# Eight-column sample products interleaved with thirds of projection k-steps in a hybrid decoder step

## The chip, the cores and the metric

One NeuronCore of a Trainium2 chip runs the whole kernel. The metric is device time in microseconds (us) of one execution; the kernel before was run three times, median 2961.64 us. Engines are named as in the profile: PE (TensorE matmul), PEld (its weight loads), DVE (VectorE), ACT (ScalarE), POOL (GpSimd), SP (SyncE, which here only issues DMAs).

## The reference

One inference step of a hybrid decoder on a prompt of 1024 tokens and a sample of 8 sequences with 4 new tokens each (1056 columns in all, cut in three thirds of 352). Layer one is a gated linear recurrence with a convolutional feed-forward part, then one shared projection gives K, V and forget gates, and layer two is forgetting attention with 16 heads of 64, again with a feed-forward part. The change lies in the attention:

```python
s = jnp.einsum("bqhd,bkhd->bhqk", q_blk, k) * scale
s = s + fq_blk[..., :, None] - fk_t[:, :, None, :]
pr = jax.nn.softmax(jnp.where(mask, s, -jnp.inf), axis=-1)
o = jnp.einsum("bhqk,bkhd->bqhd", pr, v)
```

For the prompt, keys and values are the prompt's own. For the sample, each of the 8 sequences has 256 cached rows (two pages of 128) and its new rows behind them, so the last product has one part with cached values, sequence by sequence.

## The kernel before, in words

**Precision.** Every large product is made of three: operands are split in a rounded part (names ending in H) and a rest (ending in L), and H x H, H x L and L x H are added in psum.

**Pairs and slots.** Attention goes over 8 pairs of heads (function `pair(c, t)`, numbered 0 to 7 here in order of time; `over_pairs` runs the middle ones in a loop). A pair has 17 units: unit 0 is the sample, units 1 to 8 and 9 to 16 are the prompt's query blocks of the first and second head, with 8, 1, 7, 2, 6, 3, 5, 4 key blocks of 128 in this order. PE's program is written out by hand in slots v = 0 to 18: the logits of unit v (`logits`, L975 and L978, into S_ps), some k-steps of projection (`project`), the transposes of the probabilities of unit v-1 (`turn`, L999, into T_ps), and the product with the values for unit v-2 (`product`, L1027, into O_ps). All engines do their parts of a unit in the same order: DVE reduces the logits out of psum (L1309) and normalises (L1326, L1328), ACT takes exponentials (L804), copies the transposes (PTH, L816), and DVE makes their rest (PTL, L1334).

**Products of the sample.** `product(0)` stands in slot 2. It makes one product with the new values (VN, L1008) and then, for each of 8 sequences b and 2 pages g, one with cached values (L1014): the cached page of 128 x 128 values (CC) is the stationary operand and 8 columns of probabilities (PTD) move. ACT's PTH copy of unit 1 and SP's loads of the next pair's cached keys wait for its end (semaphore pv_done).

**Projection.** During pair c, PE also projects Q, K and V of pair c+1: three jobs r = 0, 1, 2 of 8 k-steps each, 24 k-steps, none in the last pair. A k-step (`k_step`, L314) is 9 passes: three parts (H x H, H x L, L x H), each over three thirds of 352 columns. `KSTEPS[v]` says how many k-steps slot v does:

```python
KSTEPS = [2, 1, 2] + [1] * 14 + [3, 2]
```

All three jobs accumulate in the same psum slot 0, so the first k-step of a job waits until DVE has copied the job before it out of psum:

```python
if k == 0:
    pe.wait_ge(w_ready, first + 1 + 6 * t)
    pe.wait_ge(acc_read, first + 6 * t)
```

DVE makes these copies (`scaled`, L415) at fixed places of its own program: QS in its slot 5, after the reduction of the logits of unit 5; KS in its slot 13, after that of unit 13; VS at the start of the next pair. POOL multiplies the raw weights of the coming jobs by a gain, ACT and DVE split them in H and L (L296, L305) in slots 1, 7 and 14.

Of the kernel before, what the change touches and what calls it, by code (L numbers as in the profile page):

```python
# [26 lines left out]
P = 128  # L27
D = 1024
KT = D // P
# [34 lines left out]
UNIT_OF = [None] + [(h, i) for h in range(2) for i in BLOCKS]  # L64
SPLIT_SLOTS = [1, 7, 14]

KSTEPS = [2, 1, 2] + [1] * 14 + [3, 2]


def hybrid_step_kernel(nc, ins, outs):  # L70
    ctx = ExitStack()
    with ctx:
# [3 lines left out]
        def at(name, shape, dt, offset):  # L76

            return nc.alloc_sbuf_tensor_at(name, shape, dt, offset=offset)

        def region(floats):  # L80

            o = end[0]
            end[0] = o + (floats * 4 + 31) // 32 * 32
            assert end[0] <= nc.sbuf_usable_end, (end[0], nc.sbuf_usable_end)
            return o
# [8 lines left out]
        XH = at("XH", [P, KT, T], F32R, region(KT * T))  # L94
        XL = at("XL", [P, KT, T], F32R, region(KT * T))
# [209 lines left out]
            nc.vector.tensor_tensor(WL[:, par, 0:n], WR[:, par, 0:n], WH[:, par, 0:n].bitcast(F32),  # L305
                                    ALU.subtract).then_inc(w_ready, 1)

        def k_step(k, slot, wslot, xh, xl, nk, m=P):

            wh = WH[:, wslot, k * m:(k + 1) * m]  # L310
            wl = WL[:, wslot, k * m:(k + 1) * m]
            for w, x, part in ((wh, xh, 0), (wh, xl, 1), (wl, xh, 2)):
                for c in range(3):
                    mm = nc.tensor.matmul(psum[0:m, 3 * slot + c, 0:CH], w, x[:, k, c * CH:(c + 1) * CH],  # L314
                                          start=(k == 0 and part == 0), stop=(k == nk - 1 and part == 2),
                                          skip_group_check=True)
            return mm

        def job(pe, first, per, step, xh, xl, nk=KT, before_k=None, after_k=None, m=P):

            J, par = first + per * step, first % 2
            pe.wait_ge(w_ready, J + 1)
            wait(pe, acc_read, J - 1)
            for k in range(nk):
                if before_k:
                    before_k(k)
                mm = k_step(k, par, par, xh, xl, nk, m)
                if k == nk - 1:
                    mm.then_inc(job_done, 1)
                if after_k:  # L330
                    after_k(k)
# [519 lines left out]
        def _(pe):  # L851
# [69 lines left out]
            def pair(c, t):  # L921
                u0, last = UNITS * c + 2 * UNITS * t, c == NHP - 1
                steps = [] if last else [(r, k) for r in range(3) for k in range(KT)]

                def project():

                    if not steps:
                        return
                    r, k = steps.pop(0)
                    first = J_QKV + 3 * (c + 1) + r  # L930
                    if k == 0:
                        pe.wait_ge(w_ready, first + 1 + 6 * t)
                        pe.wait_ge(acc_read, first + 6 * t)
                    mm = k_step(k, 0, first % 2, XH, XL, KT)
                    if k == KT - 1:
                        mm.then_inc(job_done, 1)

                def values():

                    pe.wait_ge(acc_read, J_QKV + 3 * c + 3 + 6 * t)  # L940
                    wait(pe, pt_lo, (UNITS - 1) * (c + 2 * t))
                    wait(pe, o_read, u0)
                    for kb in range(NQB):
                        mm = nc.tensor.transpose(T_ps[:, P * kb:P * (kb + 1)], VS[:, P * kb:P * (kb + 1)],
                                                 ident[:, :])
                    mm.then_inc(v_t, 1)
                    nc.tensor.transpose(O_ps[0:NS, 0:P], VS[:, SEQ:T], ident[:, :]).then_inc(v_t, 1)
# [33 lines left out]
                def turn(v):  # L981

                    if v == 0:
                        pe.wait_ge(v_lo, c + 1 + 2 * t)
                        wait_apart(pe, p_norm, u0 + v + 1, probs_seen)
                        for g in range(2):
                            nc.tensor.transpose(T_ps[:, 2 * NS * g:2 * NS * (g + 1)],
                                                SB[0:2 * NS, 0, PAGE * g:PAGE * (g + 1)],
                                                ident[0:2 * NS, 0:2 * NS])
                        nc.tensor.transpose(T_ps[0:NS, 4 * NS:6 * NS], SB[0:2 * NS, 0, PAST:DK],  # L990
                                            ident[0:2 * NS, 0:2 * NS]).then_inc(t_done, 1)
                        return
                    if v == 1:
                        pe.wait_ge(pt_hi, u0 + 1)
                    else:
                        pe.wait_ge(pt_lo, (UNITS - 1) * c + v - 1 + 2 * (UNITS - 1) * t)
                    pe.wait_ge(p_norm, u0 + v + 1)
                    for kb in range(UNIT_OF[v][1] + 1):
                        mm = nc.tensor.transpose(T_ps[:, P * kb:P * (kb + 1)],  # L999
                                                 SB[:, v % 2, P * kb:P * (kb + 1)], ident[:, :])  # L1000
                    mm.then_inc(t_done, 1)

                def product(v):

                    if v == 0:
                        pe.wait_ge(pt_hi, u0 + 1)
                        pe.wait_ge(vn_rd, c + 1 + 2 * t)
                        nc.tensor.matmul(O_ps[:, 0:2 * NS], VN[:, :], PTD[0:NS, 4 * NS:6 * NS],  # L1008
                                         start=True, stop=False, skip_group_check=True)
                        for b in range(DB):  # L1010
                            pe.wait_ge(cc_ld[b], 32 * (2 * c + 2) + 128 * t)
                            for g in range(NPG):
                                cols = slice(2 * NS * g + 2 * DS * b, 2 * NS * g + 2 * DS * (b + 1))
                                mm = nc.tensor.matmul(O_ps[:, 2 * DS * b:2 * DS * (b + 1)],  # L1014
                                                      CC[:, b, PAGE * g:PAGE * (g + 1)], PTD[:, cols],
                                                      start=False, stop=(b == DB - 1 and g == NPG - 1),
                                                      skip_group_check=True)
                        mm.then_inc(pv_done, 1)
                        return
                    h, i = UNIT_OF[v]  # L1020
                    pe.wait_ge(pt_lo, (UNITS - 1) * c + v + 2 * (UNITS - 1) * t)
                    pe.wait_ge(o_read, u0 + v)
                    cols = slice(HD * h, HD * (h + 1))
                    for kb in range(i + 1):
                        keys = slice(P * kb, P * (kb + 1))
                        for x, y, part in ((VH, PTH, 0), (VH, PTL, 1), (VL, PTH, 2)):
                            mm = nc.tensor.matmul(O_ps[0:HD, 0:P], x[:, kb, cols], y[:, v % 2, keys],  # L1027
                                                  start=(kb == 0 and part == 0), stop=(kb == i and part == 2))
                    mm.then_inc(pv_done, 1)

                values()
                for v in range(UNITS + 2):
                    if v == 0:
                        for _ in range(KSTEPS[0]):
                            project()
                    if v < UNITS:
                        logits(v)
                    if v > 0:
                        for _ in range(KSTEPS[v]):
                            project()  # L1040
                    if 1 <= v <= UNITS:
                        turn(v - 1)
                    if v >= 2:
                        product(v - 2)

            over_pairs(pe, pair)
            for d in range(KT):
                job(pe, J_O + d, 0, 0, YH, YL, before_k=(lambda k: pe.wait_ge(o_lo, k + 1)) if d == 0 else None)
# [440 lines left out]
```

## Time and profile before

| | |
|---|---|
| three runs | 2957.82, 2961.64, 2965.15 us; median 2961.64 |
| profiled execution, span from first to last instruction | 2958.3 us |
| instructions | 43350 |
| PE, PEld busy | 96%, 93% of the span |
| DVE, ACT, POOL busy | 45%, 28%, 7% |
| mean granted TensorE clock | 0.976 of full speed |
| L1014 in all 8 pairs | 36.7 us of modelled busy time, 256 passes |
| L314 on XH, XL in all | 729.5, 714.4, 714.2 us busy for the three parts |

The profiled execution's own time is known by its span, which lies 3.3 us under the median of the runs. Matmuls are pipelined and their ends modelled, so the time of a run of matmuls is read from the start of its first to the start of what comes behind it. A group in the timeline merges neighbours; its second number is the time from its first start to its last end. A number in brackets is idle time of the engine before the instruction, with what ended it.

### The profile page before, as it was taken

The page shows a single profiled execution, that of the slowest core. Times are in us where ns is not written, and L with a number is a line of the kernel's source. Part 1 is how long each engine was busy: PE and PEld are TensorE (multiplying, and loading weights), DVE is VectorE, ACT ScalarE, POOL GpSimd, SP SyncE. Part 2 cuts the span into 40 slices and gives each one's busy share as a digit, 9 for nine tenths or more (in the row PEclk, how much of TensorE's full clock was granted, in tenths as well). Part 3 has the DMA queues.
Part 4 walks back from the last instruction along what each step waited for, and adds up shares of the span by engine and source line. Part 5 has one row for each costly group of instructions (what it writes and reads, how often), then busy time and mean ns, then how long its engine had stood idle before and what let it go on. Part 6 is the DMA issues. An engine that isn't in the chain of part 4 may idle for free.

```text
span 2958.3 us, 43350 instructions
## 1 busy us (share of the span) xinstructions
PE 2835.8 (96%) x18189; PEld 2744.2 (93%) x18189; DVE 1345.9 (45%) x1736; ACT 818.0 (28%) x1293; POOL 221.2 (7%) x138
## 2 busy tenths in 40 slices
PE   6879999999999999999999999989999999999996
PEld 6879999999999999988888888879999999999995
DVE  7655344244244244444555544553542442442443
ACT  5553221111021122333344333442211110211222
POOL 3430100000000000310000000001000000000003
PEclk9989999999999999999999999989999999999998
DMA  3003111111111111122211222101111111111111
GB/s 122 29 22 109 46 43 40 56 45 43 52 43 42 53 44 45 53 87 66 70 55 59 72 78 68 51 29 44 44 40 56 44 44 52 43 42 53 43 41 69
DMA packets 86668, 158.09 MB, mean 53 GB/s; under 512 B 17490, under 2 KB 51506, under 8 KB 86354
## 3 DMA queue, kind: packets, MB, share of 16 engines
q1 hardware_dynamic: 86482, 155.33, 16.9%
q8 instruction: 150, 2.46, 0.3%
q14 instruction: 36, 0.29, 0.0%
HBM read 141.60 MB, written 13.70 MB: 52 GB/s over the span
## 4 chain that ended last, share of the span: by engine, by line
PE 88%; DVE 5%; POOL 3%; issue 2%; ACT 1%; DMA 1%; DVEq 0%; SPq 0%; ACTq 0%; POOLq 0%
PE psum L314 74%; PE psum L975 4%; PE psum L1027 3%; PE psum L999 2%; PE psum L1014 1%; PE psum L960 1%; POOL RS L363 1%; DVE XC L1130 1%; PE psum L978 1%; POOL GI L438 1%; POOL GI L420 1%; DVE SB L1309 0%; DVE PTL L1334 0%; DVE XC L1133 0%; DVE RS L391 0%
## 5 line engine op out<-in xcount | busy, mean ns | idle before, releaser
L314 PE MATMUL psum<-XH,WH 128*128 128x352 f32 x3288 | 729.5, 330 | 21.8 <-DVE WL L305 11.5
L314 PE MATMUL psum<-XL,WH 128*128 128x352 f32 x3288 | 714.4, 326 | 0.0
L314 PE MATMUL psum<-XH,WL 128*128 128x352 f32 x3288 | 714.2, 325 | 0.0
L314 PEld LDWEIGHTS psum<-XH,WH 128*128 128x128 f32 x3288 | 557.8, 191 | 25.9 <-DVE WL L305 11.8
L314 PEld LDWEIGHTS psum<-XH,WL 128*128 128x128 f32 x3288 | 567.8, 189 | 1.6
L314 PEld LDWEIGHTS psum<-XL,WH 128*128 128x128 f32 x3288 | 562.9, 189 | 1.6
L296 ACT ACTIVATE WH<-WR 128x1024 fp32r<-128x1024 f32 (+2 forms) x217 | 215.3, 992 | 1063.7 <-PE psum L314 1052.7
L1219 DVE TENSOR_TENSOR X<-psum,X 128x1056 f32<-128x1056 f32 x64 | 80.5, 1258 | 383.3 <-PE psum L314 383.3
L305 DVE TENSOR_TENSOR WL<-WR,WH 128x1024 fp32r<-128x1024 f32 (+2 forms) x217 | 248.3, 1144 | 9.2 <-ACT WH L296 8.8
L314 PE MATMUL psum<-FYH,WH 128*128 128x352 f32 x1152 | 249.2, 324 | 0.0
L314 PE MATMUL psum<-FYH,WL 128*128 128x352 f32 x1152 | 248.3, 323 | 0.0
L314 PE MATMUL psum<-FYL,WH 128*128 128x352 f32 x1152 | 248.0, 323 | 0.0
L363 POOL TENSOR_TENSOR RS<-RS,U 128x1056 f32<-128x1056 f32 x35 | 93.3, 2664 | 2029.2 <-ACT U L346 2028.3
L403 DVE TENSOR_TENSOR GB<-psum,RS 128x704 f32<-128x704 f32 x48 | 42.8, 892 | 379.8 <-PE psum L314 379.7
L314 PEld LDWEIGHTS psum<-FYH,WL 128*128 128x128 f32 x1152 | 197.8, 188 | 0.0
L314 PEld LDWEIGHTS psum<-FYH,WH 128*128 128x128 f32 x1152 | 196.3, 189 | 0.0
L314 PEld LDWEIGHTS psum<-FYL,WH 128*128 128x128 f32 x1152 | 195.6, 188 | 0.0
L804 ACT ACTIVATE SB<-SB,nmax 128x1024 f32<-128x1024 f32 (+8 forms) x136 | 103.7, 763 | 253.9 <-DVE nmax L1309 253.8
L415 DVE TENSOR_TENSOR U<-psum,RS 128x1056 f32<-128x1056 f32 x56 | 70.4, 1257 | 227.3 <-PE psum L314 227.1
L1334 DVE TENSOR_TENSOR PTL<-psum,PTH 128x1024 fp32r<-128x1024 f32 (+7 forms) x128 | 96.6, 755 | 132.8 <-ACT PTH L816 132.6
L743 ACT ACTIVATE CB<-CB 128x1056 f32<-128x1056 f32 x48 | 52.2, 1088 | 301.1 <-DVE CB L1202 301.1
L1027 PE MATMUL psum<-PTH,VH 128*64 128x128 f32 x576 | 123.8, 246 | 0.5 <-DVE PTL L1334 0.5
(183 smaller groups left out, 3224.8 us busy)
## 6 DMA issues: line engine op xcount, KB each, us to landing
WR<-in_wfi SPq DMA_DIRECT2D x96, 512.0 KB, 3.5
WR<-in_wfo SPq DMA_DIRECT2D x64, 384.0 KB, 3.1
WR<-in_wa SPq DMA_DIRECT2D x24, 512.0 KB, 3.8
WR<-in_wqkv SPq DMA_DIRECT2D x24, 512.0 KB, 4.7
X<-in_xT SPq DMA_DIRECT2D x16, 528.0 KB, 5.0
CC<-in_ck SPq DMA_DIRECT2D x128, 64.0 KB, 1.9
NF<-nf_scratch SPq DMA_DIRECT2D x16, 512.0 KB, 5.1
CC<-in_cv SPq DMA_DIRECT2D x128, 64.0 KB, 1.9
```

The costliest lines, as they stand in the source:

```text
L296: nc.scalar.activation(WH[:, par, 0:n], WR[:, par, 0:n], ACT.Copy).then_inc(w_hi, 1)
L305: nc.vector.tensor_tensor(WL[:, par, 0:n], WR[:, par, 0:n], WH[:, par, 0:n].bitcast(F32), ALU.subtract).then_inc(w_ready, 1)
L314: mm = nc.tensor.matmul(psum[0:m, 3 * slot + c, 0:CH], w, x[:, k, c * CH:(c + 1) * CH], start=(k == 0 and part == 0), stop=(k == nk - 1 an ...
L363: nc.gpsimd.tensor_tensor(RS[:, :], RS[:, :], square_to(d), ALU.add).then_inc(sq_sum, 1)
L415: return nc.vector.tensor_tensor(thirds(out), acc(slot), thirds(RS[:, :]), ALU.mult)
L743: nc.scalar.activation(CB[:, f % 2, 0:T], CB[:, f % 2, 0:T], ACT.Gelu_apprx_tanh).then_inc(f_gelu, 1)
L804: nc.scalar.activation(SB[0:rows, v % 2, 0:n], SB[0:rows, v % 2, 0:n], ACT.Exp, bias=nmax[0:rows, v:v + 1], scale=-1.0, accum_out=lsum[0:r ...
L975: nc.tensor.matmul(S_ps[:, a:b], x[rows, q], y[rows, a:b], start=(part == 0), stop=False, skip_group_check=True)
L999: mm = nc.tensor.transpose(T_ps[:, P * kb:P * (kb + 1)], SB[:, v % 2, P * kb:P * (kb + 1)], ident[:, :])
L1027: mm = nc.tensor.matmul(O_ps[0:HD, 0:P], x[:, kb, cols], y[:, v % 2, keys], start=(kb == 0 and part == 0), stop=(kb == i and part == 2))
L1219: nc.vector.tensor_tensor(thirds(X[:, d, :]), acc(slot), thirds(X[:, d, :]), ALU.add).then_inc(acc_read, 1)
L1334: nc.vector.tensor_tensor(PTL[:, (v - 1) % 2, 0:m], T_ps[:, 0:m], PTH[:, (v - 1) % 2, 0:m].bitcast(F32), ALU.subtract).then_inc(pt_lo, 1)
```

## The change

Six thirds of k-steps (each one of the three parts, three passes) go between the products with cached values of the sequences b = 0 to 6; slot 2 does one k-step ahead of `turn(1)` instead of two and has three in all; slot 17 does two instead of three. The waits of a job's first k-step stand ahead of its first part, its signal behind its last.

```diff
-KSTEPS = [2, 1, 2] + [1] * 14 + [3, 2]
+KSTEPS = [2, 1, 3] + [1] * 14 + [2, 2]
...
-        def k_step(k, slot, wslot, xh, xl, nk, m=P):
+        def k_step(k, slot, wslot, xh, xl, nk, m=P, parts=(0, 1, 2)):
...
             for w, x, part in ((wh, xh, 0), (wh, xl, 1), (wl, xh, 2)):
                 for c in range(3):
+                    if part not in parts:
+                        continue
...
-                def project():
+                def project(parts=(0, 1, 2)):
...
-                    r, k = steps.pop(0)
+                    r, k = steps[0]
                     first = J_QKV + 3 * (c + 1) + r
-                    if k == 0:
+                    if k == 0 and 0 in parts:
                         pe.wait_ge(w_ready, first + 1 + 6 * t)
                         pe.wait_ge(acc_read, first + 6 * t)
-                    mm = k_step(k, 0, first % 2, XH, XL, KT)
-                    if k == KT - 1:
+                    mm = k_step(k, 0, first % 2, XH, XL, KT, parts=parts)
+                    if k == KT - 1 and 2 in parts:
                         mm.then_inc(job_done, 1)
+                    if 2 in parts:
+                        steps.pop(0)
...
                         for b in range(DB):
+                            if 1 <= b <= 6:
+                                project(parts=((b - 1) % 3,))
                             pe.wait_ge(cc_ld[b], 32 * (2 * c + 2) + 128 * t)
...
-                        for _ in range(KSTEPS[v]):
+                        for _ in range(KSTEPS[v] - (2 if v == 2 else 0)):
                             project()
```

## Rows read from the trace of the kernel before

**Rows 1.** The page's chain that ended last, shares of the span by engine.

```profile
PE 88%; DVE 5%; POOL 3%; issue 2%; ACT 1%; DMA 1%; DVEq 0%; SPq 0%; ACTq 0%; POOLq 0%
```

**Rows 2.** PE's waits, 1302 to 1906: us in total, times, longest.

```profile
PE psum L975 <- DVE nmax L1309: 5.3, 7, 0.9
...
PE psum L999 <- DVE PTL L1334: 1.6, 4, 0.7
```

**Rows 3.** PE's timeline, pair 0, slots 2 to 4: start, us, what.

```profile
1286.62 0.30 PE L975 MATMUL psum<-KH,QH 64*128 64x128 f32 x1
...
1287.12 0.73 PE L314 MATMUL psum<-XH,WH 128*128 128x352 f32 x3
...
1291.44 3.74 PE L1014 MATMUL psum<-PTD,CC 128*128 128x8 f32 x32
1295.11 0.64 PE L975 MATMUL psum<-KH,QH 64*128 64x512 f32 x1
...
1302.78 0.38 PE L975 MATMUL psum<-KH,QH 64*128 64x256 f32 x1
```

**Rows 4.** PE's timeline, pair 0, slots 11 and 12.

```profile
1330.04 0.49 PE L975 MATMUL psum<-KH,QH 64*128 64x512 f32 x1
...
1333.04 0.27 PE L999 MATMUL psum<-ident,SB 128*128 128x128 f32 x1
...
1334.69 0.38 PE L975 MATMUL psum<-KH,QH 64*128 64x256 f32 x1
```

**Rows 5.** Stretches: length, busy PE PEld DVE ACT POOL, granted clock, DMA.

```profile
1295.31:1302.14 6.83, 6.83 (x32) 6.02 (x32) 3.44 (x6) 2.67 (x6) 1.90 (x1) 0.50 0.41 109
1542.41:1547.90 5.49, 3.39 (x15) 3.33 (x15) 3.99 (x8) 3.44 (x5) 0.00 (x0) 0.69 0.61 205
54.50:60.71 6.21, 3.41 (x21) 3.41 (x22) 5.03 (x9) 4.31 (x5) 1.46 (x3) 1.00 0.03 4
```

**Rows 6.** Stretches, seven: logits of slot 2 to those of slot 4.

```profile
1286.62:1302.78 16.16, 16.16 (x108) 14.93 (x107) 6.15 (x13) 5.45 (x13) 1.90 (x1) 0.79 0.46 126
...
1467.00:1481.62 14.62, 14.62 (x109) 13.58 (x106) 6.04 (x13) 5.45 (x13) 1.90 (x1) 0.88 0.44 121
...
sum 111.73, PE 111.73 PEld 103.93 DVE 42.57 ACT 38.31 POOL 13.27; mean PE 15.96 PEld 14.85 DVE 6.08 ACT 5.47 POOL 1.90
```

**Rows 7.** PE's timeline, pair 0, slot 17: three k-steps, then transposes.

```profile
1353.41 0.70 PE L314 MATMUL psum<-XH,WH 128*128 128x352 f32 x3
...
1357.83 0.60 PE L999 MATMUL psum<-ident,SB 128*128 128x128 f32 x4
```

**Rows 8.** PE's timeline, pair 0: from a short fp32 pass to long ones.

```profile
1275.28 0.27 PE L947 MATMUL psum<-ident,VS 128*32 128x128 f32 x1
...
1275.88 0.64 PE L314 MATMUL psum<-XL,WH 128*128 128x352 f32 x3
```

**Rows 9.** DVE's timeline, pair 0, slot 5.

```profile
1306.81 1.09 DVE L1334 TENSOR_TENSOR PTL<-psum,PTH 128x896 fp32r<-128x896 f32 x1 [1.45 <-ACT PTH L816]
1307.81 0.95 DVE L1309 CUSTOM_DVE_ANT_0 SB<-psum,NF 128x768 f32<-128x768 f32 x1
...
1308.94 1.26 DVE L415 TENSOR_TENSOR QS<-psum,RS 128x1056 f32<-128x1056 f32 x1 [0.17 <-PE psum L314]
```

**Rows 10.** PE's timeline, pair 0, slot 5: its k-step.

```profile
1307.20 0.73 PE L314 MATMUL psum<-XH,WH 128*128 128x352 f32 x3
```

**Rows 11.** DVE's timeline, pair 6, slot 13.

```profile
1883.45 1.26 DVE L415 TENSOR_TENSOR KS<-psum,RS 128x1056 f32<-128x1056 f32 x1 [0.16 <-PE psum L314]
```

**Rows 12.** PE's timeline, pair 6, slot 13: its k-step.

```profile
1881.72 0.72 PE L314 MATMUL psum<-XH,WH 128*128 128x352 f32 x3
```

**Rows 13.** DVE's timeline, pair 0: slots 1, 2 and 16.

```profile
1287.89 0.76 DVE L1328 TENSOR_SCALAR SB<-SB,linv 128x1024 f32<-128x1024 f32 x1
...
1296.33 1.22 DVE L1334 TENSOR_TENSOR PTL<-psum,PTH 128x1024 fp32r<-128x1024 f32 x1 [5.81 <-ACT PTH L816]
...
1353.80 0.82 DVE L1334 TENSOR_TENSOR PTL<-psum,PTH 128x640 fp32r<-128x640 f32 x1 [0.42 <-ACT PTH L816]
```

## The prediction

> **What bounds the kernel now.** I read the page first: the chain that ended last runs through TensorE (PE) for 88% of the span [rows 1], so a microsecond saved or lost on PE inside the attention stage is a microsecond of time unless something else is already late there. The waits of PE from slot 4 of the first pair to the end of the seventh are small: 5.3 us ahead of logits and 1.6 us ahead of transposes, in seven pairs together [rows 2]. PE is the bound and nearly nothing pads it.
>
> Next I read PE's timeline of the first pair around the edited products. The 32 passes of the eight-column products (16 instructions, two passes each) take 1295.11 - 1291.44 = 3.67 us, 0.115 us a pass [rows 3]. Then slot 3, from its logits at 1295.11 to the logits of slot 4 at 1302.78, takes 7.67 us [rows 3]. Slot 11 works on units of the same sizes and takes 1334.69 - 1330.04 = 4.65 us [rows 4]. The difference is the clock: after 1295.31 the granted clock is 0.50 for 6.83 us, the lower of the two levels (1.2 GHz), with PE busy throughout [rows 5]. Right before it fell PE did only eight-column products.
>
> So that I need not trust one pair, I cut the span into the seven stretches from the logits of slot 2 to those of slot 4, one for each pair that has project work (pair 7 has none and is left as it is). A stretch that never drops would take 8.49 us (1286.62 to 1295.11, first pair) plus the 4.65 of slot 11, 13.14 us. The first takes 16.16 us, the third 14.62, all seven 111.73 [rows 6]. What the clock costs is 111.73 - 7 x 13.14 = 19.8 us.
>
> **The change part by part.**
>
> Clock. Two k-steps go in sixths between the products of blocks 0 to 6. Each sixth is three 352-column passes, 3 x 0.163 = 0.49 us (a k-step is nine, and three k-steps take 1357.83 - 1353.41 = 4.42 us [rows 7]), between groups of four short passes, 4 x 0.115 = 0.46 us, so half of the time is dense work. If the clock holds, 19.8 us come back; if not, none or part. I take -19.8, because the stretches that fell had no dense pass among the products, and the bound on the other side is 0.
>
> Weight loads. Interleaving could also hide the short passes' weight loads under long passes. Where a short fp32 pass goes over into long ones now, from the transpose at 1275.28 to the second triple at 1275.88 is 0.60 us [rows 8], which is one short pass (0.115) and three long ones (0.49): the switch saves nothing and costs nothing. The Trainium skill, page "TensorE: Matmul & The Clock Gate", section "Step-by-step: what each phase is for", says that TensorE pulls weight loads ahead of matmuls in flight, so that the next weights load while the current matmul runs. By that rule the loads of the short passes would go under the long ones, and the sum would be (d) below. In rows the most to be had is the spare time of 18 long passes, 18 x (0.163 - 0.115) = 0.86 us a pair, 6 us in all; by the row it is 0, and I take 0. On the other side, a cost of one short pass at each of six switches is 6 x 0.115 x 7 = 4.8 us.
>
> The k-step pulled forward. Slot 2 now carries three k-steps instead of two, slot 17 two instead of three. The sum of PE work is unchanged, but the first job of each pair now ends with the k-step of slot 4 instead of slot 5 (2+1+3+1+1 = 8), and the second ends in slot 12 instead of 13. So the first k-step of the next job stands in slot 5, and in slot 13, one slot earlier too. It waits for acc_read: all these jobs accumulate in psum slot 0, and VectorE (DVE) must copy it out first. DVE's program has that copy (L415) fixed in its slots 5 and 13, behind the reduction of that same slot's logits. Before, the copy ran beside the work between the last k-step of one job and the first of the next, a whole slot; now PE meets the copy in the slot in which it is made.
>
> The size: in slot 5 DVE starts the reduction at 1307.81, then idles 0.17 us for PE's last k-step and copies QS from 1308.94 in 1.26 us [rows 9]. With the job long done, the copy starts at 1308.77 and ends at 1310.03. PE would have started its k-step at 1307.20 [rows 10]: a wait of 2.83 us and a hand-over. That lies between 0 and the 0.17 us that DVE now idles at the hand-over the other way; I take 0.05, so 2.88 us. The reduction can't come earlier: DVE is held until 1306.81 by PTL, which waits for ACT's copy of PE's own transposes [rows 9], so the chain moves with PE. Behind the blocked k-step stand, in PE's order, turn(4), product(3) and the logits of slot 6, and ACT and DVE wait for those. In slot 13 the same blocks come, with KS. The last of the 14 places, pair 6 slot 13: the copy of KS at 1883.45 after 0.16 idle for PE [rows 11], the k-step now at 1881.72 [rows 12]: 1883.29 + 1.26 + 0.05 - 1881.72 = 2.88 us. 14 x 2.88 = +40.3 us. Little of it can be paid back: if the 6.9 us of waits in [rows 2] all went, 33 us would stay, and nothing removes them. Bounds 33 and 14 x (2.83 + 0.17) = 42; I keep 40.3.
>
> The clock after those waits. An idle PE of 2.9 us can lose the clock. Two nearby rows: an idle 5.49 - 3.39 = 2.10 us was followed by the low level (mean 0.69 over the stretch), one of 6.21 - 3.41 = 2.80 us was not (1.00) [rows 5]. One of two, so I take 7 of 14. A short fall costs what it cost in the third stretch, 14.62 - 13.14 = 1.5 us (half of the first's) [rows 6]; 7 x 1.5 = +10.5 us, bounds 0 and 14 x 1.5 = 21.
>
> Slots 2, 3 and 17. In slot 2 turn(1) comes one k-step earlier. Its input is normalised by 1287.89 + 0.76 = 1288.65 [rows 13], and PE, with one k-step of 4.42 / 3 = 1.47 us from 1287.12 [rows 3], is there at 1288.6: 0 to 0.1 us, 0.7 at most in all. In slot 17 the transposes move from 1357.83 to 1356.36 [rows 7], and DVE's PTL is over at 1354.62 [rows 13]: 0. Product(0) ends one k-step later against the pair's start; ACT's copy PTH(1), X's sample copies and SP's loads of the next keys wait for it, the latter needed only by the next pair, POOL's gains not at all. PTL(1) was ready 1297.55 - 1295.11 = 2.44 us after the products [rows 3, 13], PE needs it 1333.04 - 1330.04 = 3.0 us after the next logits start [rows 4]: covered by 0.6 us. The first cached values are read up to one k-step sooner; they are issued first and from slot 0 on: 0, at most 1.47 x 7 = 10. No instruction or DMA is added.
>
> Sum: -19.8 + 40.3 + 10.5 = +31.0 us. On the profiled execution's span, 2958.3, that is 2989.3; the median of the runs lies 3.3 us (0.1%) above that span, so 2992.6, and I say 2992.
>
> **The rivals.** (a) The clock does not hold through the interleaved products, since half of the passes are still short: no 19.8 back, 3012. For it: the falls came with these very passes; against it: every second half microsecond is dense now. (b) Faster: the wait at slots 5 and 13 is not there, 2961.6 - 19.8 = 2942. It decides at 19.8 / 14 = 1.4 us a wait: below that the change wins. For it: DVE idles 1.45 us ahead of PTL in slot 5 [rows 9], so it could be earlier if PE's transposes were; against it: that idle ends by PE's own work, and the order in DVE's program puts the copy behind logits that PE issues just before it blocks. (c) No change, 2962: the wait is about 1.4 us because PE arrives later at slot 5 in the new order than I worked out. (d) Loads do hide under the long passes: 2992 - 6 = 2986.
>
> **How the numbers follow.** Forecast 0.74; (a) 0.10; (b) 0.06; (c) 0.05; (d) 0.05. The forecast's bounds run from 2982 (no fall after a wait) less 6 (loads hidden) = 2976 to 2982 + 21 (a fall after each) + 5 (switches) = 3008. The range takes in (a)'s 3012 above and 3 us of spread between runs below: 2973 to 3012. A measurement of this kernel tells about 0.3%, 9 us, from no change. Slower holds the forecast, (a) and (d), 0.89; same (c), 0.05; faster (b), 0.06.
>
> **What would show it.** Right: PE waits at the k-steps of slots 5 and 13 for DVE's L415, 14 times, 2.9 us each; full clock over slot 3 of pairs 0 to 6, their stretch at 13.14 + 1.47 = 14.6 us; low clock right after some of the new waits. Wrong: waits at the k-steps under 1.4 us, or a granted clock of 0.50 after the products as before.

## The result, and the profile after

The changed kernel takes 3005.93 us (median of 4 runs, 3000.64 to 3010.12) against 2962.89 us before: a ratio of 1.0146, 95% interval 1.0133 to 1.0159. It is slower by 43 us. Lines moved: the k-steps are L316 now, DVE's copies out of psum L417, the products with cached values L1020, logits L979, transposes L1003, DVE's reduction L1315 and its PTL L1340.

First the page's chain that ended last, by engine. It looks as before [rows 1], a little less PE and a little more issue and DVE:

```profile
span 2998.6 us, 43350 instructions
...
PE 87%; DVE 6%; POOL 3%; issue 3%; ACT 2%; DMA 0%; DVEq 0%; ACTq 0%; POOLq 0%
```

The same number of instructions, 40.3 us more span (2998.6 against 2958.3). PE's waits over pairs 0 to 6 (engine, line, what it waited for, us in total, times, longest) say where most of it is:

```profile
PE psum L316 <- DVE KS L417: 18.8, 7, 2.7
PE psum L316 <- DVE QS L417: 18.7, 7, 2.7
PE psum L979 <- DVE nmax L1315: 5.4, 7, 0.9
...
PE psum L1003 <- DVE PTL L1340: 1.1, 3, 0.6
```

Two rows are new, the others are those of [rows 2]. Seven times each, PE stands at the first k-step of a job until DVE has copied the job before it. DVE's timeline of pair 0, slot 5:

```profile
1306.04 1.09 DVE L1340 TENSOR_TENSOR PTL<-psum,PTH 128x896 fp32r<-128x896 f32 x1 [1.39 <-ACT PTH L818]
1307.05 0.95 DVE L1315 CUSTOM_DVE_ANT_0 SB<-psum,NF 128x768 f32<-128x768 f32 x1
...
1307.92 1.25 DVE L417 TENSOR_TENSOR QS<-psum,RS 128x1056 f32<-128x1056 f32 x1
```

and PE's in the same place:

```profile
1306.43 0.23 PE L982 MATMUL psum<-maskB,identB 128*128 128x128 bf16 x1
1309.33 1.22 PE L316 MATMUL psum<-XH,WH 128*128 128x352 f32 x3 [2.67 <-DVE QS L417]
1310.34 1.08 PE L316 MATMUL psum<-XL,WH 128*128 128x352 f32 x3
...
1314.48 0.23 PE L982 MATMUL psum<-maskB,identB 128*128 128x128 bf16 x1
1314.52 0.73 PE L316 MATMUL psum<-XH,WH 128*128 128x352 f32 x3
```

DVE goes from the reduction to the copy without a pause, where before it idled for PE [rows 9]; PE is the one that waits. The 2.67 us are counted from the modelled end of the matmul before; from start to start it is 1309.33 - 1306.43 = 2.90 us, where the k-step of the next slot, which has nothing to wait for, follows 1314.52 - 1314.48 = 0.04 us behind. And the triple at 1309.33 takes 1.22 us, where that of [rows 10] takes 0.73: its granted clock is 0.50, the lower level (1.2 GHz). Here it fell in the wait itself; in pair 6, slot 13, it was 1.00 through the wait and fell about a microsecond after PE had gone on (length, busy PE, PEld, DVE, ACT, POOL, granted clock, DMA share, GB/s):

```profile
1306.66:1309.33 2.67, 0.01 (x1) 0.04 (x1) 2.63 (x6) 1.03 (x2) 0.00 (x0) 0.91 0.04 11
1309.33:1310.34 1.01, 1.01 (x3) 1.01 (x4) 0.59 (x1) 0.00 (x0) 0.00 (x0) 0.50 0.00 0
...
1919.29:1921.98 2.69, 0.00 (x0) 0.03 (x1) 2.65 (x6) 1.03 (x2) 0.00 (x0) 1.00 0.00 0
1921.98:1923.02 1.04, 1.04 (x6) 1.04 (x7) 0.60 (x1) 0.00 (x0) 0.00 (x0) 1.00 0.30 126
...
1923.70:1926.50 2.80, 2.80 (x25) 2.68 (x23) 0.42 (x1) 0.38 (x1) 0.00 (x0) 0.50 0.10 39
```

How often, the stretches from the logits of slot 5 to those of slot 6 show, and from slot 13 to 14; some rows of slot 5 with its sum, then the same for slot 13:

```profile
1305.17:1313.76 8.59, 5.92 (x42) 5.38 (x40) 4.27 (x7) 2.41 (x5) 0.00 (x0) 0.80 0.09 25
1401.06:1410.79 9.73, 7.06 (x41) 6.48 (x39) 4.27 (x7) 2.41 (x5) 0.00 (x0) 0.67 0.12 34
1500.93:1508.18 7.25, 4.58 (x42) 4.08 (x40) 4.27 (x7) 2.42 (x5) 0.00 (x0) 1.00 0.02 4
...
sum 55.96, PE 37.29 PEld 33.61 DVE 29.87 ACT 16.88 POOL 0.00; mean PE 5.33 PEld 4.80 DVE 4.27 ACT 2.41 POOL 0.00
...
1634.10:1641.35 7.25, 4.56 (x42) 4.09 (x40) 4.26 (x7) 2.53 (x5) 0.00 (x0) 1.00 0.18 75
...
sum 60.83, PE 42.02 PEld 38.31 DVE 29.87 ACT 17.68 POOL 0.00; mean PE 6.00 PEld 5.47 DVE 4.27 ACT 2.53 POOL 0.00
```

In the kernel before, the same stretches have these sums and no low clock (slot 5, slot 13):

```profile
sum 30.69, PE 30.69 PEld 28.08 DVE 23.07 ACT 16.12 POOL 0.00; mean PE 4.38 PEld 4.01 DVE 3.30 ACT 2.30 POOL 0.00
...
sum 30.65, PE 30.65 PEld 28.08 DVE 22.86 ACT 16.89 POOL 0.00; mean PE 4.38 PEld 4.01 DVE 3.27 ACT 2.41 POOL 0.00
```

A stretch with the wait and full clock takes 7.25 us, 2.87 more than 4.38; five of the 14 are so, the other nine have a clock of 0.67 to 0.81. Together 55.96 + 60.83 - 61.34 = 55.5 us more: 14 x 2.87 = 40.2 of wait, 15.3 of low clock.

The stretch from slot 2 to slot 4, which answers to [rows 6] (one k-step, 1.47 us, is in it that was not):

```profile
1287.26:1302.00 14.74, 14.74 (x117) 13.68 (x116) 4.94 (x10) 5.17 (x12) 1.90 (x1) 1.00 0.40 113
...
1481.45:1497.78 16.33, 16.33 (x117) 15.18 (x116) 5.99 (x13) 5.49 (x13) 1.90 (x1) 0.90 0.38 109
...
sum 108.03, PE 108.00 PEld 100.25 DVE 37.74 ACT 37.22 POOL 13.27; mean PE 15.43 PEld 14.32 DVE 5.39 ACT 5.32 POOL 1.90
```

Four of seven hold full clock, three (pairs 2, 5 and 6) still fall after the products. Against 111.73 and seven k-steps more, 111.73 + 10.3 - 108.03 = 14.0 us are won. The sum is 55.5 - 3.7 (this stretch as it stands, 111.73 - 108.03) - 10.3 (slot 17 without its third k-step, taken at 1.47 us each) = +41.5 us, against 40.3 of span: the account closes to 1.2 us. It is the account of one execution, the shortest of four: the runs of 3000.64, 3004.00, 3007.86 and 3010.12 us have granted clocks of 0.975, 0.974, 0.972 and 0.972, so the number of falls is likely to differ between them.

### The profile page after: what moved, and what is told of

It reads as the page before. It is cut to its first block, busy times and chain, and to the rows that moved or that the text cites. A ratio compares the mean times of both kernels' runs of the same rounds, so it can differ in the third digit from the quotient of the medians.

```text
span 2998.6 us, 43350 instructions
## 1 busy us (share of the span) xinstructions
PE 2839.8 (95%) x18189; PEld 2746.0 (92%) x18189; DVE 1345.5 (45%) x1736; ACT 818.8 (27%) x1293; POOL 221.2 (7%) x138
## 4 chain that ended last, share of the span: by engine, by line
PE 87%; DVE 6%; POOL 3%; issue 3%; ACT 2%; DMA 0%; DVEq 0%; ACTq 0%; POOLq 0%
PE psum L316 74%; PE psum L979 4%; PE psum L1033 3%; PE psum L1003 2%; PE psum L1020 1%; DVE SB L1315 1%; PE psum L964 1%; POOL RS L365 1%; DVE XC L1136 1%; POOL GI L440 1%; PE psum L982 1%; POOL GI L422 1%; DVE PTL L1340 1%; DVE RS L393 0%; ACT PTH L818 0%
## 5 line engine op out<-in xcount | busy, mean ns | idle before, releaser
L316 PE MATMUL psum<-XH,WH 128*128 128x352 f32 x3288 | 729.5, 330 | 58.7 <-DVE KS L417 18.8
L316 PE MATMUL psum<-XH,WL 128*128 128x352 f32 x3288 | 716.6, 326 | 0.0
L316 PE MATMUL psum<-XL,WH 128*128 128x352 f32 x3288 | 715.1, 326 | 0.0
L316 PEld LDWEIGHTS psum<-XH,WH 128*128 128x128 f32 x3288 | 556.3, 190 | 64.2 <-issue 41.1
L316 PEld LDWEIGHTS psum<-XH,WL 128*128 128x128 f32 x3288 | 567.6, 189 | 1.6
L316 PEld LDWEIGHTS psum<-XL,WH 128*128 128x128 f32 x3288 | 561.5, 189 | 1.6
L316 PE MATMUL psum<-FYH,WH 128*128 128x352 f32 x1152 | 249.2, 324 | 0.0
L316 PE MATMUL psum<-FYH,WL 128*128 128x352 f32 x1152 | 248.3, 323 | 0.0
L316 PE MATMUL psum<-FYL,WH 128*128 128x352 f32 x1152 | 248.1, 323 | 0.0
L316 PEld LDWEIGHTS psum<-FYH,WL 128*128 128x128 f32 x1152 | 197.8, 188 | 0.0
L316 PEld LDWEIGHTS psum<-FYH,WH 128*128 128x128 f32 x1152 | 196.2, 189 | 0.0
L316 PEld LDWEIGHTS psum<-FYL,WH 128*128 128x128 f32 x1152 | 195.6, 188 | 0.0
L417 DVE TENSOR_TENSOR U<-psum,RS 128x1056 f32<-128x1056 f32 x56 | 70.4, 1257 | 227.2 <-PE psum L316 227.0
L1340 DVE TENSOR_TENSOR PTL<-psum,PTH 128x1024 fp32r<-128x1024 f32 (+7 forms) x128 | 96.7, 755 | 163.2 <-ACT PTH L818 163.1
```

Source lines behind the costliest of these rows:

```text
L417: return nc.vector.tensor_tensor(thirds(out), acc(slot), thirds(RS[:, :]), ALU.mult)
L1340: nc.vector.tensor_tensor(PTL[:, (v - 1) % 2, 0:m], T_ps[:, 0:m], PTH[:, (v - 1) % 2, 0:m].bitcast(F32), ALU.subtract).then_inc(pt_lo, 1)
```

## The experiments

Each ran beside the kernel before on the same chip, e1 to e4 on one, e5 to e8 on a second, e9 on a third; ratios are to the kernel before. Counts of falls are those of one profiled execution each. The theory is the prediction's, two terms of it: 14 waits for a copy that stands too late in DVE's program, with low clock behind most, and a smaller gain from the interleaved products. The main rival is that the interleaving itself costs the time.

**e1_copies_earlier.** DVE's copies move with PE's jobs:

```diff
-                    if v == 5 and c < NHP - 1:
+                    if v == 4 and c < NHP - 1:
...
-                    if v == 13 and c < NHP - 1:
+                    if v == 12 and c < NHP - 1:
```

> The changed kernel with DVE's copies of QS and KS in its slots 4 and 12 instead of 5 and 13; PE's order untouched. Theory (the added time is PE waiting at the first k-steps of slots 5 and 13 for these copies, 14 x 2.87 us, and clock falls after the waits): the waits vanish, and what the interleaving gives back, some 14 us, stays: 2943 to 2953 us, no PE wait on L417 for QS or KS above 0.3 us, no low clock in slots 5 and 13. Rival (interleaving or the third k-step in slot 2 costs the time itself): 2985 us or more, the products' stretch as long as in the changed kernel.

Measured: 2945.28 us, ratio 0.9952 (0.9935 to 0.9968). Its PE waits over the seven pairs have no row for QS or KS:

```profile
PE psum L979 <- DVE nmax L1315: 5.4, 7, 0.9
PE psum L948 <- DVE VS L417: 4.9, 6, 1.0
PE psum L948 <- issue: 2.2, 1, 2.2
PE psum L1003 <- DVE PTL L1340: 0.6, 3, 0.3
```

Now DVE is the one that waits, in slot 4, and its 0.90 us cost nothing:

```profile
1304.63 1.26 DVE L417 TENSOR_TENSOR QS<-psum,RS 128x1056 f32<-128x1056 f32 x1 [0.90 <-PE psum L316]
```

So two numbers in DVE's program are worth some 60 us, and the interleaved kernel without the waits is faster than the one before. The rival falls.

**e2_schedule_alone.** The list alone, on the kernel before:

```diff
-KSTEPS = [2, 1, 2] + [1] * 14 + [3, 2]
+KSTEPS = [2, 1, 3] + [1] * 14 + [2, 2]
```

> The kernel before with the new list of k-steps alone (three in slot 2, all ahead of the transposes, two in slot 17); nothing is interleaved. Theory: the waits at slots 5 and 13 are all there, 14 x 2.87 = 40 us, with some 15 us of low clock after them, and the clock falls after the products as in the kernel before: 3008 to 3022 us. Rival (the interleaving costs the time): 2954 to 2972 us.

Measured: 3031.50 us, ratio 1.0249 (1.0225 to 1.0272). The direction is the theory's, the size is outside what was expected. The stretch from slot 2 to 4, then slots 5 and 13 (first rows and sums):

```profile
1287.78:1303.89 16.11, 16.11 (x117) 15.07 (x116) 5.98 (x13) 5.45 (x13) 1.90 (x1) 0.89 0.40 115
...
sum 123.55, PE 123.55 PEld 115.69 DVE 42.48 ACT 38.35 POOL 13.27; mean PE 17.65 PEld 16.53 DVE 6.07 ACT 5.48 POOL 1.90
...
1307.04:1315.83 8.79, 6.10 (x41) 5.57 (x39) 4.27 (x7) 2.42 (x5) 0.00 (x0) 0.81 0.01 4
...
sum 63.60, PE 44.91 PEld 41.01 DVE 29.86 ACT 16.86 POOL 0.00; mean PE 6.42 PEld 5.86 DVE 4.27 ACT 2.41 POOL 0.00
...
sum 67.19, PE 48.41 PEld 44.46 DVE 29.86 ACT 17.70 POOL 0.00; mean PE 6.92 PEld 6.35 DVE 4.27 ACT 2.53 POOL 0.00
```

The waits have the same size (a stretch at full clock takes 7.24), but low clock follows 13 of the 14 and is longer: 63.60 + 67.19 - 61.34 - 40.2 = 29 us, where 15 were expected. The products' low clock is there as well, 123.55 - 7 x 14.61 = 21 us. Of the 16 us over the middle of the expected range, the first makes 14 and the second 1. Why low clock follows more of the waits here is not shown.

**e3_slot0_gives.** The extra k-step of slot 2 comes from slot 0, so jobs end in slots 5 and 13 again and DVE's program stays:

```diff
-KSTEPS = [2, 1, 3] + [1] * 14 + [2, 2]
+KSTEPS = [1, 1, 3] + [1] * 14 + [3, 2]
```

> The changed kernel with the extra k-step of slot 2 taken from slot 0 instead of slot 17 (1, 1, 3, 1 ... 3, 2), so that jobs end in slots 5 and 13 as in the kernel before. Theory: no wait at the first k-step of a job; 14 to 20 us of clock come back: 2943 to 2953 us, plus up to 1.4 us a pair if the logits of slot 0 wait for DVE with one k-step less ahead of them, so at most 2963. Rival (interleaving costs the time): 2985 us or more.

Measured: 2946.38 us, ratio 0.9957 (0.9941 to 0.9974). Another way to the same end: what counted was not that slot 2 does a third k-step but that a job's end passed DVE's copy. The time shows no loss from the k-step that slot 0 gave. In the profiled execution all seven stretches hold full clock:

```profile
sum 103.48, PE 103.36 PEld 95.80 DVE 34.67 ACT 36.50 POOL 13.27; mean PE 14.77 PEld 13.69 DVE 4.95 ACT 5.21 POOL 1.90
```

**e4_earlier_no_interleave.** As e1_copies_earlier, and:

```diff
-                            if 1 <= b <= 6:
-                                project(parts=((b - 1) % 3,))
...
-                        for _ in range(KSTEPS[v] - (2 if v == 2 else 0)):
+                        for _ in range(KSTEPS[v]):
```

> As e1_copies_earlier, but nothing interleaved: three whole k-steps ahead of the transposes in slot 2. Theory: no waits and no clock won: the time of the kernel before, 2955 to 2971 us, low clock after the products of each pair. The difference to e1_copies_earlier is the interleaving's own worth, 10 to 20 us. Rival (the earlier k-step costs in itself): 2975 us or more.

Measured: 2958.70 us, ratio 0.9988 (0.9978 to 0.9997). Without waits and without interleaving the old time is back, and all seven stretches fall. Sums of e4, then of e1:

```profile
sum 120.35, PE 120.35 PEld 112.24 DVE 42.44 ACT 38.38 POOL 13.27; mean PE 17.19 PEld 16.03 DVE 6.06 ACT 5.48 POOL 1.90
```

```profile
1639.81:1656.12 16.31, 16.31 (x118) 15.17 (x116) 5.99 (x13) 5.47 (x13) 1.90 (x1) 0.90 0.38 111
...
sum 106.39, PE 106.36 PEld 98.49 DVE 36.73 ACT 36.94 POOL 13.28; mean PE 15.19 PEld 14.07 DVE 5.25 ACT 5.28 POOL 1.90
```

The interleaving's own worth is 2958.70 - 2945.28 = 13.4 us, and 120.35 - 106.39 = 14.0 of it lies in this one stretch. e1 still falls in two pairs.

**e5_one_copy_earlier.** Of e1's two edits the one for QS alone.

> The changed kernel with DVE's copy of QS alone a slot earlier (slot 4), KS left in slot 13. Theory (each place pays by itself): the 7 waits in slot 5 go, 7 x 2.87 = 20 us, with the 5 us of low clock behind them, those in slot 13 stay: 2974 to 2986 us, about half way from the changed kernel to e1_copies_earlier. Rival (the waits are one chain, and PE waits in slot 13 for what it did not wait for in slot 5, or one earlier copy frees both): 2996 us or more, or 2952 or less.

Measured: 2976.04 us, ratio 1.0055 (1.0037 to 1.0072), 30 us under the changed kernel and 31 above e1. The row for KS stays, the one for QS is gone:

```profile
PE psum L316 <- DVE KS L417: 18.8, 7, 2.7
```

Each place pays for itself.

**e9_kstep_behind.** The changed kernel, with the blocked k-step last in slots 5 and 13:

```diff
-                    if v > 0:
+                    late = v in (5, 13)
+                    if v > 0 and not late:
...
+                    if late:
+                        project()
```

> The changed kernel, but in slots 5 and 13 PE does the transposes and the product first and the waiting k-step last; DVE's copies stay in its slots 5 and 13. Theory (the wait is the time from the logits' end to the copy's end, less what PE does in between): transposes and product are 1.4 us of work, of which PTL delays some 0.7, so a wait of 2.9 us becomes two of about 0.7 each: 14 x 1.4 = 20 us instead of 40 lost, and no low clock after waits this short: 2963 less 14 plus 20, 2960 to 2976 us. If the waits keep their 2.9 us in sum (the copy moves back with PE's work): 2995 us or more.

Measured: 2962.42 us, ratio 1.0002 (0.9993 to 1.0012). The waits of the seven pairs, and slot 5's stretches (first and sum):

```profile
PE psum L1003 <- DVE PTL L1343: 8.8, 18, 0.6
...
PE psum L316 <- DVE QS L417: 3.0, 7, 0.4
PE psum L316 <- DVE KS L417: 3.0, 7, 0.4
```

```profile
1305.48:1311.24 5.76, 4.79 (x42) 4.03 (x40) 4.17 (x7) 2.45 (x6) 0.00 (x0) 1.00 0.13 38
...
sum 40.36, PE 33.58 PEld 28.28 DVE 29.22 ACT 17.20 POOL 0.00; mean PE 4.80 PEld 4.04 DVE 4.17 ACT 2.46 POOL 0.00
```

A place now costs 40.36 / 7 - 4.38 = 1.4 us instead of 2.87, as expected, in two waits of some half a microsecond and, as above, some 0.2 us more at each from start to start; none of these stretches of slot 5 has low clock, nor has any of slot 13's, which take 5.77 or 5.78 us. The wait is the copy's end less what PE has to do until then.

**e6_sixths_later, e7_whole_ksteps, e8_three_inside** look for a better version. e6 is e3 with the thirds ahead of sequences 2 to 7:

```diff
-                            if 1 <= b <= 6:
-                                project(parts=((b - 1) % 3,))
+                            if 2 <= b <= 7:
+                                project(parts=((b - 2) % 3,))
```

e7 is e3 with two whole k-steps ahead of sequences 3 and 6:

```diff
-                            if 1 <= b <= 6:
-                                project(parts=((b - 1) % 3,))
+                            if b in (3, 6):
+                                project()
```

e8 is e1 with three k-steps inside, a third ahead of each sequence and one behind the last; slot 0 gives the third k-step:

```diff
-KSTEPS = [2, 1, 3] + [1] * 14 + [2, 2]
+KSTEPS = [1, 1, 4] + [1] * 14 + [2, 2]
...
-                            if 1 <= b <= 6:
-                                project(parts=((b - 1) % 3,))
+                            project(parts=(b % 3,))
...
                         mm.then_inc(pv_done, 1)
+                        project(parts=(2,))
                         return
...
-                        for _ in range(KSTEPS[v] - (2 if v == 2 else 0)):
+                        for _ in range(KSTEPS[v] - (3 if v == 2 else 0)):
```

> e3_slot0_gives with the six thirds ahead of sequences 2 to 7 instead of 1 to 6. If the falls still seen after the products come from the eight short passes left at the end, they go: 2938 to 2946 us. If the place does not matter: 2943 to 2950, as e3. If the head matters (transposes, new values, eight short passes in a row): falls ahead of the end, 2948 to 2958.

> e3_slot0_gives with two whole k-steps, ahead of sequences 3 and 6, instead of six thirds; same work, two switches instead of six, runs of 12, 12 and 8 short passes. If two dense stretches of 1.5 us are enough for the clock: 2942 to 2949 us, as e3 or 1 us less. If the splitting in thirds is what holds the clock: falls after the products again in most pairs, 2950 to 2960.

> e1_copies_earlier with three k-steps inside the products, a third ahead of each of the eight sequences and one behind the last, the third k-step taken from slot 0 (1, 1, 4, 1 ... 2, 2). More dense work among the short passes should hold the clock in all seven pairs: 2938 to 2945 us. If the wait of ACT's copy for the longer products costs (transposes of slot 3 wait for PTL): 2948 or more.

Measured: 2943.26 us, ratio 0.9944 (0.9927 to 0.9961); 2943.23 us, 0.9940 (0.9923 to 0.9956); 2942.44 us, 0.9939 (0.9922 to 0.9956). All three beat both kernels; among themselves and against e1 and e3 the intervals overlap. In none of the profiled executions does a stretch from slot 2 to 4 fall; the sum of e7, then e8's, which hold 1.00 with 16.3 us each, two k-steps more than before:

```profile
sum 103.38, PE 103.26 PEld 95.75 DVE 34.58 ACT 36.40 POOL 13.28; mean PE 14.75 PEld 13.68 DVE 4.94 ACT 5.20 POOL 1.90
```

```profile
1284.77:1301.03 16.26, 16.26 (x127) 15.04 (x125) 5.47 (x12) 5.42 (x13) 1.90 (x1) 1.00 0.37 107
...
sum 114.11, PE 113.98 PEld 105.18 DVE 38.23 ACT 38.29 POOL 13.28; mean PE 16.28 PEld 15.03 DVE 5.46 ACT 5.47 POOL 1.90
```

e7 shows that the cut into thirds is not needed: two dense stretches of a whole k-step do as well. Whether the place (e6) helps over e3 stays open, since e3's profiled execution did not fall either and the times overlap.

## Why the prediction was right, and where its sizes were off

The forecast was 2992 with 2973 to 3012; 3006 came, slower as said, but 14 us over the forecast and nearer to rival (a)'s 3012. It lies within the range because the range was drawn up to that rival. By its own steps:

**The k-step pulled forward: right.** 14 x 2.88 = 40.3 us was said; 14 x 2.87 = 40.2 is in the stretches. e1 and e3 take the waits away in two independent ways, e5 half of them, e9 half of each. Next to nothing was paid back later, as argued: the small waits stand nearly as they stood.

**The clock at the products: right in kind, the term too large.** -19.8 us was taken as if the clock held in every pair. It held in four of seven, so the sign of being right (full clock over slot 3) came in four pairs and the sign of being wrong in three; the gain was 14.0 us (13.4 by e1 against e4). Of the 5.8 us that are missing, three falls of some 1.5 us make 4.6; most of the rest is slot 2 (below). The step that failed is the choice of the full value, with rival (a) as all or nothing; the runs showed something between: in the profiled executions, one each, the same interleaving fell in three pairs of the changed kernel, two of e1 and none of e3.

**The clock after the waits: right in kind, the term too small.** Seven falls at 1.5 us, 10.5, were said; nine came and cost 15.3 us, 1.7 each. Two falls more make 3.0 of the 4.8 us that were missing, the price makes 1.8, since pair 1's stretches of 9.73 us lost 2.5. The count came from one row of two; a third row of the trace before, with PE idle for 8.18 - 4.87 = 3.31 us and a low clock behind, would have made it two of three, or nine of 14:

```profile
89.02:97.20 8.18, 4.87 (x21) 4.87 (x22) 6.21 (x7) 4.23 (x7) 4.20 (x3) 0.79 0.18 65
```

That idle is longer than the 2.9 us in question, and three rows are few: nine is no more than a better guess. In e2 it was 13 of 14 and 29 us, 2.2 each, over the bound of 21 that the prediction gave for all of them. So the price of 1.5 us, taken from a dense stretch, was not an upper bound either; a fall after a wait can cost more.

These two terms, 5.8 and 4.8 us, both erred the same way and make up the distance from +31 to the account's +41.5. Most of the rest of the distance to the measured time is the spread of the runs: their median lies 3005.9 - 2998.6 = 7.3 us over the profiled span, where the prediction took 3.3.

**Weight loads: right.** Products with six thirds take, from the first short pass to the next logits:

```profile
1290.79:1297.36 6.57, 6.57 (x52) 6.55 (x51) 0.34 (x2) 0.00 (x0) 1.04 (x1) 1.00 0.37 108
```

Apart, the two would be 3.67 + 2 x 1.47 = 6.61 us [rows 3, 7]. Next to nothing is hidden and nothing is added, and rival (d), which needed 0.86 us a pair, falls; PEld is busy for 6.55 of the 6.57 us. The Trainium skill, page "TensorE: Matmul & The Clock Gate", section "Step-by-step: what each phase is for", says that TensorE pulls weight loads ahead of matmuls in flight. Read as a promise that a mix of long and short passes is faster than the two apart, it does not hold here: the measured 0.04 us decides.

**Slots 2, 3 and 17: nearly right.** Slot 2 grew by 1297.36 - 1287.26 - 8.49 = 1.61 us, 0.14 more than the k-step, some 1 us in seven pairs, where 0 to 0.1 and 0.7 at most were given for the transposes' wait; the sum took 0. Rivals (b) and (c) needed a wait of 1.4 us or less at the k-steps; e9, which made it so, is the no-change result that (c) gave a time for.

## What to carry to other kernels

When a hand-written order moves one step of a chain, look up every engine's program for the place where the next link is fixed: here one accumulator with one copy at a fixed slot turned a moved k-step into 14 waits of 2.87 us, and moving the copies by one slot turned a loss of 43 us into a gain of about 15. A gain on the clock is worth what the stretch loses now only if it holds each time (here 14.0 of 19.8 us came back); count it at part of that, and price an idle stretch with the low clock that may follow. Where the wait could not go, work that was ready, put ahead of the blocked instruction, halved its price here.

## What was not expected of the hardware

Where the clock falls is not fixed by the instructions of the stretch alone: the seven pairs run the same ones there, yet in the changed kernel four held after the products and three did not, and of 14 equal waits nine were followed by the low level. With the waits and no interleaving (e2) the last pairs repeat each other, 9.72, 9.73 and 9.74 us in slot 5, each with low clock; what decides it is not shown. The shorter pauses in e9, 0.4 to 0.6 us twice in each of its 14 stretches, never lost it.
